# The first stage of a two-block network: input order, norm sums, modulation products in column groups, and projection by parts

### Which function is being tuned?

```python
sh1x, sc1x, ... = jnp.split((jax.nn.silu(c) @ w_ada[l] + b_ada[l])[:, None, :], N_MOD, axis=-1)
sh1c, sc1c, ... = jnp.split(jax.nn.silu(c_ctx) @ w_ada[l] + b_ada[l], N_MOD, axis=-1)
...
hc = _modulate(_rms_norm(ctx, norm1_g[l]), sh1c, sc1c)
...
hx = _modulate(_rms_norm(x, norm1_g[l]), sh1x, sc1x)
y_x, _, _ = _token_mixer(hx, *tm, s_f, s_b)     # begins with hx @ w_in
```

### What was edited?

The four changes, all in the first stage:

- ctx, the constants and x are loaded ahead of the modulation blocks, and the first four projection units lie between those blocks; the later modulation rows and units are issued in another order.
- TensorE sums all eight squared parts of ctx and x itself (eight products each); VectorE's additions of parts 1 to 5 are gone.
- The silu'd condition vectors are widened to 32 columns (30 of them zero), and product k goes to the 32 PSUM partitions of column group k mod 4. The four partial rows are added by the flip, now a product with a 0/1 matrix `row_pick`.
- The projection is taken in pairs of parts (0-2, 2-4, 4-6, 6-8) between the modulation blocks, and there are 16 small filling products.

```diff
-        modrow = at("modrow", [2, 2, 4 * P], arena + 4096)
+        modrow = at("modrow", [P, 2, 4 * P], arena + 4096)
+        c2_wide = at("c2_wide", [P, KD, 32], arena)
+        row_pick = at("row_pick", [P, 2], arena + 1024)
...
+            small(ctxt[:], a["ctx"], ctx_in)
+            small(averages[:], a["averages"], consts_in)
+            small(x[:], a["x"], x_in)
+            small(pv[:], a["pv"], consts_in)
+            ada_blocks(0)
+            stream_unit("s0", 0, 0)
+            stream_unit("s0", 1, 1)
+            ada_blocks(1)
+            stream_unit("s0", 2, 2)
+            stream_unit("s0", 3, 3)
+            ada_blocks(2)
+            ada_blocks(3)
...
-                    ins = mm(banks[6 + j % 2][0:2, :], c2[:, k], adab[j % 2][:, k], start=(k == 0), stop=(k == KD - 1))
+                    g = 32 * (k % 4)
+                    ins = mm(banks[6 + j % 2][g:g + 32, :], c2_wide[:, k], adab[j % 2][:, k], start=(k < 4), stop=(k >= 4))
...
-                    ins = nc.tensor.transpose(banks[2 + j % 2][:, 2 * i:2 * i + 2],
-                                              modrow[:, j % 2, i * P:(i + 1) * P], ident[0:2, 0:2])
+                    ins = mm(banks[6 + j % 2][:, 2 * i:2 * i + 2], modrow[:, j % 2, i * P:(i + 1) * P], row_pick[:],
+                             start=True, stop=True)
...
-                for n, k in enumerate((0, 6, 7)):
-                    if n < 2:
-                        pe.wait_ge(*((sum_ready, i + 1) if n == 0 else (sq_ready, 8 * i + 8)))
-                    ins = mm(banks[4][:, i * N1:(i + 1) * N1], over_d, (sq, sqx)[i][:, k, 0:N1], start=(n == 0), stop=(n == 2))
+                for k in range(KD):
+                    pe.wait_ge(sq_ready, 8 * i + k + 1)
+                    ins = mm(banks[4 + i][:, 0:N1], over_d, (sq, sqx)[i][:, k, 0:N1], start=(k == 0), stop=(k == KD - 1))
...
+            pe.wait_ge(consts_in, 32)
+            mean_square(RMS_CTX)
+            mean_square(RMS_X)
             mod_rows(0)
-            mod_rows(1, 5, lambda: mean_square(RMS_CTX))
+            fill(4)
             flip_rows(0)
-            mod_rows(2, 1, lambda: mean_square(RMS_X))
+            fill(12)
+            first_tile(0)
+            mod_rows(1)
+            first_tile(1)
             flip_rows(1)
+            tile_blocks(0, 2, 4)
+            tile_blocks(1, 2, 4)
+            mod_rows(2)
+            first_tile(2)
+            flip_rows(2)
+            tile_blocks(2, 2, 4)
+            first_tile(3)
             mod_rows(3)
-            flip_rows(2)
-            for s, k0, k1_ in ((0, 0, 4), (1, 0, 4), (0, 4, 6), (1, 4, 6), (2, 0, 6), (3, 0, 6)):
...
-            for s in range(4):
-                tile_blocks(s, 6, KD).then_inc(unit_used, 1)
+            tile_blocks(3, 2, 4)
+            flip_rows(3)
+            for k in (4, 6):
+                for s in range(SLOTS):
+                    ins = tile_blocks(s, k, k + 2)
+                    if k == 6:
+                        ins.then_inc(unit_used, 1)
```

More of the change, by code:

```diff
@@ L304, in bass_two_blocks @@
         hi_ready, lo_ready, unit_used, banks_free = sems("hi_ready lo_ready unit_used banks_free")
-        first_in, small_in, w2_in, ctx_in, x_in = sems("first_in small_in w2_in ctx_in x_in")
+        first_in, small_in, w2_in, ctx_in, x_in, consts_in = sems("first_in small_in w2_in ctx_in x_in consts_in")
         stage_in, gdn_in, fills = sems("stage_in gdn_in fills")
@@ L316, in bass_two_blocks @@
         act_seq, dve_seq = sems("act_seq dve_seq")
-        part_seq, sum_seq, sum_ready, warm, sq_seq, var_ready, mean_sq = sems("part_seq sum_seq sum_ready warm sq_seq var_ready mean_sq")
+        part_seq, warm, sq_seq, var_ready, mean_sq = sems("part_seq warm sq_seq var_ready mean_sq")
         mean_out, cent_pool, mean_twice, shifted = sems("mean_out cent_pool mean_twice shifted")
@@ L508, in _, with ada_blocks @@
             small(ident[:], a["ident"], first_in)
-            for j in range(4):
+            def ada_blocks(j):
                 if j >= 2:
@@ L579, in group_blocks @@
                                 .then_inc(landed[j], 16)
+                    ada_rows(0)
+                    slot_units(4, 5)
+                    ada_rows(1)
+                    slot_units(5, 6)
                     sp.wait_ge(std_ready, 2)
                     sp.wait_ge(ada_done, 3)
-                    ada_rows(0)
-                    ada_rows(1)
-                    slot_units(4, 5)
                     ada_rows(2)
-                    slot_units(5, 6)
+                    slot_units(6, 7)
                     ada_rows(3)
-                    slot_units(6, 7)
+                    slot_units(7, 8)
                     ada_rows(4)
-                    slot_units(7, 8)
                     ada_rows(5)
-                    sp.wait_ge(ada_done, 4)
-                    ada_rows(6)
                     sp.wait_ge(cleared, 1)
@@ L599, in _ @@
                             small(w2[r0:r0 + RANK, d], a["gla_w2"][d], w2_in)
[L600 to L604, removed]
+                    slot_units(8, 12)
+                    sp.wait_ge(ada_done, 4)
+                    for p in range(6, 12):
                         ada_rows(p)
@@ L638, in _ @@
             pool.memset(eps6[:, 1:2], 1e-5).then_inc(fills, 1)
+            pool.memset(c2_wide[:], 0.0).then_inc(fills, 1)
             pool.sem_inc(banks_free, SLOTS)
@@ L991, in _, with mod_rows @@
             pe.wait_ge(csil_ready, 1)
-            def mod_rows(j, behind=None, beside=None):
+            def mod_rows(j):
                 if j >= 2:
                     pe.wait_ge(modrow_ready, j - 1)
+                    pe.wait_ge(mod_taken, j - 1)
                 for k in range(KD):
@@ L999, in mod_rows @@
                         pe.wait_ge(ada_in[j % 2][k // 4], 16 * (j // 2) + 16)
-                    ins = mm(banks[6 + j % 2][0:2, :], c2[:, k], adab[j % 2][:, k], start=(k == 0), stop=(k == KD - 1))
-                    if k == behind:
-                        beside()
+                    g = 32 * (k % 4)
+                    ins = mm(banks[6 + j % 2][g:g + 32, :], c2_wide[:, k], adab[j % 2][:, k], start=(k < 4), stop=(k >= 4))
                 ins.then_inc(ada_done, 1)
@@ L1007, in flip_rows @@
                 pe.wait_ge(modrow_ready, j + 1)
-                if j >= 2:
-                    pe.wait_ge(mod_taken, j - 1)
+                pe.wait_ge(warm, 2)
                 for i in range(4):
-                    ins = nc.tensor.transpose(banks[2 + j % 2][:, 2 * i:2 * i + 2],
-                                              modrow[:, j % 2, i * P:(i + 1) * P], ident[0:2, 0:2])
+                    ins = mm(banks[6 + j % 2][:, 2 * i:2 * i + 2], modrow[:, j % 2, i * P:(i + 1) * P], row_pick[:],
+                             start=True, stop=True)
                 ins.then_inc(mod_flipped, 1)
             def mean_square(i):
-                pe.wait_ge(ctx_in, 48)
-                if i == RMS_X:
-                    pe.wait_ge(std_ready, 1)
-                for n, k in enumerate((0, 6, 7)):
-                    if n < 2:
-                        pe.wait_ge(*((sum_ready, i + 1) if n == 0 else (sq_ready, 8 * i + 8)))
-                    ins = mm(banks[4][:, i * N1:(i + 1) * N1], over_d, (sq, sqx)[i][:, k, 0:N1], start=(n == 0), stop=(n == 2))
+                for k in range(KD):
+                    pe.wait_ge(sq_ready, 8 * i + k + 1)
+                    ins = mm(banks[4 + i][:, 0:N1], over_d, (sq, sqx)[i][:, k, 0:N1], start=(k == 0), stop=(k == KD - 1))
                 ins.then_inc(ms_ready, 1)
@@ L1034, in tile_blocks, with first_tile @@
                 return ins
+            def first_tile(s):
+                pe.wait_ge(lo_ready, s + 1)
+                pe.wait_ge(banks_free, s + 1)
+                tile_blocks(s, 0, 2)
+            pe.wait_ge(consts_in, 32)
+            mean_square(RMS_CTX)
+            mean_square(RMS_X)
             mod_rows(0)
-            mod_rows(1, 5, lambda: mean_square(RMS_CTX))
+            fill(4)
             flip_rows(0)
-            mod_rows(2, 1, lambda: mean_square(RMS_X))
+            fill(12)
+            first_tile(0)
+            mod_rows(1)
+            first_tile(1)
             flip_rows(1)
-            mod_rows(3)
-            flip_rows(2)
-            for s, k0, k1_ in ((0, 0, 4), (1, 0, 4), (0, 4, 6), (1, 4, 6), (2, 0, 6), (3, 0, 6)):
[L1044 to L1051, removed]
-            for s in range(4):
-                tile_blocks(s, 6, KD).then_inc(unit_used, 1)
+            tile_blocks(0, 2, 4)
[5 more added lines that the diff above has]
+            first_tile(3)
+            mod_rows(3)
+            tile_blocks(3, 2, 4)
[5 more added lines that the diff above has]
+                        ins.then_inc(unit_used, 1)
             lin("w_q", N1, half0, tiles=(0, 4))
             pe.wait_ge(rank_lo, WLR_ROUNDED)
-            pe.wait_ge(modrow_ready, 4)
+            pe.wait_ge(mod_taken, 4)
             m = 0
@@ L1681, in root @@
                 act.wait_ge(ms_ready, i + 1)
```

(40 more changed lines are left out.)

### What does the profiler show before the change?

One profiled execution on the slowest core, in us unless ns is written; L12 is line 12 of the kernel. 1 busy time (PEld: TensorE's weight loads), 2 busy tenths in 40 slices (PEclk: granted clock), 3 DMA queues, 4 the chain that ended last, 5 costly groups with the idle time before them and its releaser, 6 DMA issues.

```text
span 1281.2 us, 26319 instructions
## 1 busy us (share of the span) xinstructions
PE 1257.2 (98%) x9155; PEld 1166.8 (91%) x9155; DVE 719.1 (56%) x1661; ACT 711.4 (56%) x1283; POOL 882.1 (69%) x387
## 2 busy tenths in 40 slices
PE   9999999999999999999899999999999999999997
PEld 3688899999988898898799999999999999999986
DVE  3989861142487773275763246555633766555633
ACT  3656644554666665476532347666755556666743
POOL 0457957578869888964432227888788887888795
PEclk9999999999999999999998989999999999999999
DMA  9985255356646655733322115555566555555562
GB/s 371 401 338 197 83 199 166 123 154 189 187 132 206 190 174 179 212 107 110 99 82 67 50 49 173 180 176 181 154 185 192 175 182 156 191 181 179 158 194 76
DMA packets 66020, 217.71 MB, mean 170 GB/s; under 512 B 9896, under 2 KB 17320, under 8 KB 62608
## 3 DMA queue, kind: packets, MB, share of 16 engines
q1 hardware_dynamic: 65936, 216.56, 52.9%
HBM read 215.48 MB, written 1.05 MB: 169 GB/s over the span
## 4 chain that ended last, share of the span: by engine, by line
issue 37%; POOL 37%; PE 22%; ACT 1%; POOLq 1%; DVE 1%; DMA 1%; ACTq 0%; DVEq 0%; SPq 0%
POOL w_lo L644 36%; PE bank L757 10%; PE bank L1090 5%; PE bank L849 3%; PE bank L858 1%; PE bank L853 1%; POOL w_lo L651 1%; DMA w_raw<-in_s 1%; ACT w_hi L1619 0%; POOLq L641 0%; PE bank L695 0%; PE bank L700 0%; ACT h L1619 0%; PE bank L696 0%; POOLq L643 0%
## 5 line engine op out<-in xcount | busy, mean ns | idle before, releaser
L644 POOL TENSOR_TENSOR w_lo<-w_raw,w_hi 128x1024 fp32r<-128x1024 f32 x340 | 814.5, 2407 | 361.4 <-ACT w_hi L1619 360.4
L1619 ACT ACTIVATE w_hi<-w_raw 128x1024 fp32r<-128x1024 f32 (+1 forms) x372 | 378.1, 1020 | 125.5 <-PE bank L858 40.9
L757 PE MATMUL bank<-a_hi,w_hi 128*128 128x264 f32 (+3 forms) x704 | 200.5, 285 | 0.1
L757 PE MATMUL bank<-a_hi,w_lo 128*128 128x264 f32 (+3 forms) x704 | 200.2, 284 | 0.0
L757 PE MATMUL bank<-a_lo,w_hi 128*128 128x264 f32 (+3 forms) x704 | 199.9, 284 | 0.0
L734 PE MATMUL bank<-a_parts,w_hi 128*128 128x256 f32 x960 | 173.8, 284 | 0.2
L734 PEld LDWEIGHTS bank<-a_parts,w_hi 128*128 128x128 f32 x960 | 149.7, 192 | 1.0 <-ACTq L1876 0.5
L734 PE MATMUL bank<-a_parts,w_lo 128*128 128x256 f32 x480 | 135.8, 283 | 0.0
L757 PEld LDWEIGHTS bank<-a_hi,w_hi 128*128 128x128 f32 x704 | 132.8, 189 | 0.4 <-DVE a_lo L3500 0.3
L757 PEld LDWEIGHTS bank<-a_lo,w_hi 128*128 128x128 f32 x704 | 132.9, 189 | 0.1
L757 PEld LDWEIGHTS bank<-a_hi,w_lo 128*128 128x128 f32 x704 | 132.9, 189 | 0.0
(11 more groups left out here) (521 smaller groups left out, 2793.4 us busy)
## 6 DMA issues: line engine op xcount, KB each, us to landing
w_raw<-in_s SPq DMA_DIRECT2D x284, 512.0 KB, 3.6
w_raw<-in_down SPq DMA_DIRECT2D x48, 512.0 KB, 3.5
adaw<-in_w_ada SPq DMA_DIRECT2D x16, 1024.0 KB, 10.4
w_raw<-in_down SPq DMA_DIRECT2D x24, 384.0 KB, 3.1
adab<-in_w_ada_first SPq DMA_DIRECT2D x8, 1024.0 KB, 8.9
ctxt<-in_ctx SPq DMA_DIRECT2D x1, 1024.0 KB, 11.3
x<-in_x SPq DMA_DIRECT2D x1, 1024.0 KB, 15.2
out_h<-h SPq DMA_DIRECT2D x4, 256.0 KB, 2.6
```

The costliest lines, as they stand in the source:

```text
L644: pool.tensor_tensor(w_lo[:, s], w_raw[:, s], w_hi[:, s].bitcast(F32), ALU.subtract) \
L757: ins = mm(banks[bank][:, tk], w_[:, s, k], x_[:, k, tk], start=(m == 0), stop=(m == 3 * KD - 1))
L1619: return nc.scalar.activation(out_, in_, f, **kw)
```

### How long did it take before?

| what | value |
|---|---|
| time, median of 3 | 1279.85 us |
| the profiled execution's own time | 1282.98 us |
| its span | 1281.2 us |
| TensorE busy | 1257.2 us (98%) |
| GpSimd busy | 882.1 us (69%) |
| VectorE busy | 719.1 us (56%) |
| ScalarE busy | 711.4 us (56%) |
| mean granted TensorE clock | 0.988 |
| mean DMA rate | 170 GB/s |

### What happened to the run time?

New time over old: 1.0086, so slower.

The kernel after took 1291.02 us (median of 5, 1289.43 to 1292.36) against 1279.85 us before (median of 5, 1276.14 to 1281.34): a ratio of 1.0086, 95% interval 1.0067 to 1.0104. It is slower by 11 us where 9 us faster was forecast.

The account below looks back on a forecast made before the run. TensorE was taken to bound the first stage: 22.5 + 22 for tiles + 3 x 2 for blocks + 2 for flips = 52.5 us against 62.66. Less 1 us for waits, 1279.85 - 9 = 1271 us, range 1265 to 1284.

Parts of the forecast that it names:

- Column groups take a block from 7.03 to about 2 us: First stage, modulation products on TensorE: if the four 32-column groups run at the same time, each block falls to about 2 us.
- TensorE bounds the first stage: TensorE, busy without a real gap from 7 to 62.66 us, sets the stage's length; predicted gain there 10 us.
- The first tile at about 22.5 us: First projection's start: block 0 loaded at about 15 us, then copy, flip, gain and two splits, giving 22.5 us.
- The ten added norm products: Norm sums on TensorE: ten more products, early, when TensorE would otherwise wait for transfers.
- VectorE's 5.4 us for a pair of parts: First projection: VectorE needs less than TensorE's 5.6 us of tiles plus a block, so TensorE bounds and ends at 52.5 us.
- Downstream the next units should land in time: After the first projection: TensorE stays full and the next units' loads should arrive in time; no cost was given.
- VectorE's row sums start about 10 us earlier: VectorE after the first stage: row sums start earlier by about as much as the projection's 10 us gain.
- 1 us for all new waits: Whole kernel: 1 us was taken off the 10 us gain for new waits, leaving 9 us.
- The way to the other side: First stage: column groups do not overlap, projection ends at 70.5 us, about 1287 us; slower by over 0.2% had chance 0.20.
- The sentence on the lower clock behind idle time: TensorE idle at 7 to 10 us may be granted its lower clock for a while, costing some microseconds.

### Why was the prediction wrong?

The main cause: VectorE's row sums ran late, and TensorE's first product of the attention's decay logits had to wait for them. That product needs a remainder (`lrs`) that VectorE makes after ten blocks of row sums, and it came at 91.25 us where before the change it came at 80.67. Two delays make up these 10.6 us. VectorE began the sums 6.5 us late (60.97 against 54.45 us), since in the first stage it stood idle for modulation rows that TensorE flipped late. And it waited 4.28 us for the load of row block 6, which had gone out at 46 us before the change and now at 72 us, behind four projection units. TensorE stopped for 6.52 us at 85 us, with a stretch at the lower clock behind it. By the first product behind the logits TensorE was 10.3 us late (101.50 us against 91.24): 1.5 us when that projection began (81.88 against 80.34), 6.5 us for the stop, and the rest, 2.2 us, fits the 5 us behind the stop in which products started 0.43 us apart and not 0.23. The measured difference of the medians is 11.2 us.

Both sources were shown by undoing them. With the later loads put back in their old order alone, VectorE's wait was gone and the ratio to the kernel before fell from 1.0086 to 1.0053. With each modulation block and flip taken ahead of the tiles alone, the sums began at 51.04 us and the ratio was 1.0029. With both it was 1.0011, not to be told from the kernel before. The intervals of the last two overlap (1.0012 to 1.0046 and 0.9994 to 1.0029), so that the old load order adds something to the new order of blocks is shown by the trace (VectorE's wait for row 6 fell from 8.75 to 1.68 us) more than by the time. How late a product far downstream came (the first of `vc`, 153.51 us before the change) follows how late the remainder was: 10.3 and 10.6 us with the whole change, 5.1 and 5.1 with the blocks ahead of the tiles, 2.7 and 3.8 with the old load order, 0.6 and -1.0 with both.

The transfers fell behind at the same time: 27.0 MB in the first 80 us against 30.9 MB, which would be 9.4 us at 417 GB/s. That this is the growth of the span is not shown to be more than chance. With the old load order alone 31.0 MB were moved by 80 us, as much as before, and the kernel was still 0.53% slower. It matters which bytes come late; the count alone does not give the time. Full transfers fit the other half of the outcome, that no gain was left with both repairs: 31.6 MB by then, more than before, brought nothing more.

Point by point:

- **Column groups take a block from 7.03 to about 2 us.** Right: 1.92 us. The Trainium skill, "TensorEngine Tiling (Array Packing)", section Theoretical Speedup, gives up to 4x for a stationary side of at most 32 columns; the trace agrees, with 7.03 / 1.92 = 3.7x.
- **TensorE bounds the first stage, so time taken from it is gained.** This step failed first. A busy share of 98% was read as the bound. Yet with the column groups alone put into the kernel before, 20 us fewer of products gained nothing (ratio 1.0017, 0.9999 to 1.0035): they had filled waits for the blocks' loads (8.7 us of waits appeared), the tiles began only 2.5 us earlier and then ran at the lower clock, and VectorE's row sums began no earlier (54.63 against 54.45 us).
- **The first tile at about 22.5 us.** It came at 26.70 us. The ten added norm products were called early and free; the sixteen ran from 11.37 to 20.13 us, partly at the lower clock (granted clock 0.67 at 10 to 15 us), and block 0 stood behind them. So this term was mis-sized. What it costs depends on the order. With the sums given back to VectorE on top of both repairs, block 0 came 3.8 us earlier and the time didn't change. In the change's own order it was not tested, but one trace speaks against calling it free: with only the later loads put back, in an execution where the same norm products had the full clock, block 0 came 2.1 us earlier and the first projection ended 2.3 us earlier (62.40 against 64.70 us). Part of VectorE's late start may come from here.
- **VectorE's 5.4 us for a pair of parts is less than TensorE spends on it, so TensorE sets the pace: 52.5 us.** The pace was compared, the order was not. On TensorE block j+1 stands behind tiles that need the splits of block j, so flip, split, tile and next block form one chain. VectorE idled 4.7 and 8.0 us for flips. TensorE idled 2.7 us, and its next twelve tile products took 5.9 us (36.26 to 42.15 us), where twelve at full clock take 2.8 (0.23 us each). The end was 64.70 us, and 58.80 us with the blocks taken ahead.
- **Downstream the next units should land in time.** This is the step that costs the gain even in a good order. With both repairs the projection ended 4.9 us ahead of the kernel before, but TensorE waited 4.25 us, until 79.35 us, for the next projection's units, with DMA at 0.98 since the start. The sum used the 428 GB/s for the first 4.8 MB only; the transfers were as full for the next 26 MB. GpSimd stands close behind as a second bound: in the kernel before it made the eight remainders for this projection without a pause from 60.19 to 80.30 us, and no run tells what faster loads alone would have gained.
- **The later issue order was passed over.** The prediction had VectorE's row sums start about 10 us earlier. They started 6.5 us later, and row 6, issued behind four units whose slots come free only as GpSimd makes remainders, made VectorE wait 4.28 us more. The sum had 1 us for all new waits; the stop at 85 us alone took 6.5.
- **The way to the other side** was given to groups that don't overlap, which was wrong; that its 1287 us lies nearer to the 1291 us measured is luck. The sentence on the lower clock behind idle time held in the profiled execution: granted clock 0.67 at 10 to 15 us, and also 0.55 at 35 to 40 and 0.83 at 80 to 100.

The Trainium skill, "TensorE: Matmul & The Clock Gate", section What's actually happening, says that the default state is throttled, that activity releases the throttle, and names two states, 1.2 and 2.4 GHz. The trace agrees on two levels: tile products after the 2.68 us idle started 0.43 us apart, others 0.23 us, and a window's 0.55 or 0.67 is a mixture of the two.

Still open: how the loss splits between the two sources to better than a few tenths of a per cent, and how much of the late start the norm products make. The ten executions with the old load order alone spread over 10 us, the fastest (1281.73 us) with a mean granted clock of 0.991 and the slowest (1291.57 us) with 0.983; what sets the clock in one execution and not in another was not tested.

### What carries over to other kernels?

An engine that is 98% busy need not be the bound when the transfers beside it are nearly full too: look at the DMA share over the whole stretch up to the first point where it falls, and add up all bytes to there, not only those of the first tile. An in-order issue queue turns each wait for an engine into lost transfer time for everything behind it, so price a new load order by the waits that it puts ahead of loads, and by when each load is first needed. When products are interleaved with work that depends on them, write down the chain on each engine in program order before comparing rates.

### What did the runs show of the hardware?

- Eight float32 products of 128 x 32 by 128 x 512 over four column groups took 1.92 us at full clock, 3.7 times faster than eight of two columns in one group; half a block (eight records) took 1.07 us at full clock and 1.93 us at the lower one.
- Short idle times can bring the lower clock: after 2.68 us (with the whole change) and after 4.25 us (with both repairs) TensorE started products 0.43 us apart for some 4 to 6 us. It is not so every time: the sixteen norm products for ctx and x ran partly at the lower clock after 4.61 us idle (5.38 us for those of ctx), and in another execution wholly at full clock after 3.84 us (3.69 us). Work that was removed from TensorE was in part paid back in this way.
- VectorE's reciprocal of 256 float32 columns took 1.76 us, against 0.69 us for a multiplication of 512. Two of them stand in front of the first split.
- With both repairs the loads ran at 395 GB/s as a mean over the first 80 us, with the 16 DMA engines 98% busy.
